# Mixer A's values are projected first, tile by tile, with the weights' rows laid out plainly

## What was changed

Three things are changed together. The values of mixer A (groups 4 and 5) are projected first, half a group for each tile, right after the tile has been turned; the queries and keys follow when all four tiles are there. The values' weights (chunk 2) are loaded third, after tiles 0 and 1 of x and ahead of tiles 2 and 3. The rows of the chunks of `w_in` are laid out as `(c p)`, so that the normalised row is written in plain order. The projections of the other mixers keep their order. `KC` is 8, `NT` is 4.

```diff
-    for i in range(NT + 1):
-        plan += [("ln1", i)] if i < NT else []
-        plan += [("hT", i - 1)] if i else []
-        plan += [("table",)] if i == 1 else []
-    plan += project(A, range(6))
+    plan = [("ln1", 0), ("ln1", 1), ("hT", 0), ("table",)]
+    for i in range(NT):
+        plan += project(A, (4 + i // 2,))[i % 2 * KC // 2:(i % 2 + 1) * KC // 2]
+        plan += [("ln1", i + 2)] if i + 2 < NT else []
+        plan += [("hT", i + 1)] if i + 1 < NT else []
+    plan += project(A, range(4))
...
-        win_d = w_in[0].rearrange("(p c) n -> p c n", c=KC)
+        win_d = w_in[0].rearrange("(c p) n -> p c n", p=P)
...
+            def load_in(g):
+                wide = g == 11
+                sp.dma_start(fv if wide else ring[:, g, :].rearrange("p (c n) -> p c n", c=KC),
+                             win_d[:, :, g * GW:(g + 1) * GW + H * wide]).then_inc(s_win[g], 16)
+
             for i in range(NT):
                 sp.dma_start(xo[:, i, :], x[0, i * P:(i + 1) * P, :]).then_inc(s_xin[i], 16)
                 if i == 0:
                     sp.dma_start(lnb[:], ln1.to_broadcast([P, D])).then_inc(s_ln1b, 16)
-
-            for g in range(12):
-                wide = g == 11
-                sp.dma_start(fv if wide else ring[:, g, :].rearrange("p (c n) -> p c n", c=KC),
-                             win_d[:, :, g * GW:(g + 1) * GW + H * wide]).then_inc(s_win[g], 16)
-                if g == 2:
+                if i == 1:
+                    load_in(2)
+
+            for g in (0, 1, *range(3, 12)):
+                load_in(g)
+                if g == 1:
 
                     landed(sp, ("table",), 2)
                     sp.dma_start(table_d, table_rows).then_inc(s_tabout, 16)
...
-                    if (m, g, step) == (A, 0, 0):
-                        turned(pe, ("hT", NT - 1), 2)
+                    if m == A and g >= 4 and step % (KC // 2) == 0:
+                        turned(pe, ("hT", 2 * (g - 4) + 2 * step // KC), 2)
...
-                    normalise(hrow[:, i % 2, :], xo[:, i, :], rs[:, 0, i:i + 1]).then_inc(s_hrow, 1)
+                    dve.scalar_tensor_tensor(out=hrow[:, i % 2, :], in0=xo[:, i, :], scalar=rs[:, 0, i:i + 1], in1=lnb[:],
+                                             op0=ALU.mult, op1=ALU.mult).then_inc(s_hrow, 1)
```

More of the change, by code:

```diff
@@ L56, in project @@
         return [("proj", m, g, s) for g in groups for s in range(KC)]
-    plan = []
-    for i in range(NT + 1):
-        plan += [("ln1", i)] if i < NT else []
-        plan += [("hT", i - 1)] if i else []
-        plan += [("table",)] if i == 1 else []
-    plan += project(A, range(6))
+    plan = [("ln1", 0), ("ln1", 1), ("hT", 0), ("table",)]
[4 more added lines that the diff above has]
+    plan += project(A, range(4))
     fill = {A: project(B, range(6)), B: project(C, range(6)),
```

## What the kernel has to compute

```python
def reference(x, ...):
    h = rmsnorm(x, ln1[l])
    x = x + hybrid_mixer(h, w_in[l], ...)      # attention of mixers A, B, C, D
    h2 = rmsnorm(x, ln2[l])
    x = x + hier_moe(h2, ...)                  # 32 experts, two for each token
    return rmsnorm(x, ln_f)

def hybrid_mixer(h, w_in, ...):
    proj = h @ w_in                            # (512 x 1024) @ (1024 x 3076)
    qa, ka, va, qb, kb, vb, qc, kc, vc, qd, kd, vd, zf = jnp.split(
        proj, [GROUP_W * i for i in range(1, 13)], axis=-1)     # GROUP_W = 256
    ...
```

## The kernel as it stood

| | |
|---|---|
| time of the kernel, median of 3 runs | 677.46 us |
| lowest and highest of the runs | 674.11, 677.64 us |
| span of the profiled execution (of its own time nothing further is given) | 674.3 us |
| TensorE busy (matmul) | 569.1 us, 84% |
| VectorE busy | 186.8 us, 28% |
| ScalarE busy | 142.3 us, 21% |
| GpSimd busy | 62.2 us, 9% |
| mean granted TensorE clock | 0.929 |
| HBM traffic | 232 GB/s over the span |
| TensorE's share of the chain that ended last | 70% |
| DMA's share of that chain | 17% |

### One profiled run, no edit

How to read it: one execution, slowest core, us unless ns; L and a number is a source line. 1 busy time by engine, 2 the same in 40 slices (tenths; PEclk the granted TensorE clock), 3 DMA queues, 4 the chain that set the end, 5 groups by cost and what they waited for, 6 DMA issues and landing times.

```text
span 674.3 us, 7053 instructions
## 1 busy us (share of the span) xinstructions
PE 569.1 (84%) x2560; PEld 305.9 (45%) x2560; DVE 186.8 (28%) x544; ACT 142.3 (21%) x359; POOL 62.2 (9%) x86
## 2 busy tenths in 40 slices
PE   3899999999989999899998659998787887777810
PEld 2447457754667855655655434542222222222200
DVE  3100222245553241212546631210000001010137
ACT  4200222323332340223312112121111111011013
POOL 3000000000000000000000210211111111110016
PEclk9799999999998999999998759998888889798865
DMA  9997180200025000711100658999999999999554
GB/s 304 311 320 272 63 312 1 63 0 1 0 92 221 1 1 0 286 57 64 49 14 32 243 201 334 391 418 417 418 417 417 414 415 420 404 418 389 193 219 196
DMA packets 48045, 148.14 MB, mean 220 GB/s; under 512 B 9186, under 2 KB 21474, under 8 KB 39824
## 3 DMA queue, kind: packets, MB, share of 16 engines
q1 hardware_dynamic: 39048, 138.99, 53.3%
q0 software_dynamic: 4608, 8.40, 3.3%
q10 hardware_dynamic: 4360, 0.36, 0.6%
HBM read 139.31 MB, written 16.81 MB: 232 GB/s over the span
## 4 chain that ended last, share of the span: by engine, by line
PE 70%; DMA 17%; DVE 5%; issue 3%; POOL 2%; ACT 1%; SPq 1%; POOLq 0%; DVEq 0%; ACTq 0%
PE bank_P L799 17%; DMA ring<-in_w_up_dram 14%; PE bank_S L965 13%; PE bank_P L887 9%; PE bank_P L810 6%; PE bank_O L871 4%; PE bank_S L841 4%; PE bank_T L859 3%; PE bank_P L803 2%; PE bank_O L991 2%; PE bank_P L991 2%; PE bank_T L771 1%; PE bank_P L820 1%; PE bank_P L902 1%; PE bank_T L931 1%
## 5 line engine op out<-in xcount | busy, mean ns | idle before, releaser
L965 PE MATMUL bank_S<-ring,gb 128*64 128x512 f32 x480 | 123.2, 672 | 36.4 <-issue 20.7
L799 PE MATMUL bank_P<-hT,ring 128*128 128x512 f32 x256 | 124.8, 619 | 0.7 <-ACT hT L594 0.7
L965 PEld LDWEIGHTS bank_S<-ring,gb 128*64 128x64 f32 x480 | 39.3, 153 | 118.8 <-issue 118.8
L642 ACT ACTIVATE sc<-sc,negmax 128x128 f32<-128x128 f32 (+3 forms) x80 | 44.3, 554 | 113.2 <-DVE negmax L1212 113.2
L799 PEld LDWEIGHTS bank_P<-hT,ring 128*128 128x128 f32 x256 | 45.8, 196 | 47.4 <-issue 44.9
L887 PE MATMUL bank_P<-ring,vv 128*128 128x512 f32 x128 | 61.4, 612 | 1.9 <-ACT vv L594 1.9
L1212 DVE CUSTOM_DVE_ANT_0 sc<-bank_S,gb 128x128 f32<-128x128 f32 (+3 forms) x80 | 36.4, 489 | 91.8 <-PE bank_S L841 47.8
L871 PEld LDWEIGHTS bank_O<-vv,pt 128*128 128x128 f32 x320 | 45.8, 194 | 20.6 <-issue 15.8
L1346 DVE COPY sc<-bank_S 128x256 f32<-128x256 f32 x16 | 6.8, 424 | 150.6 <-PE bank_S L973 150.6
L810 PE MATMUL bank_P<-ring,hT 128*128 128x256 f32 x192 | 46.1, 384 | 0.0
L871 PE MATMUL bank_O<-vv,pt 128*128 128x64 f32 x320 | 43.8, 268 | 2.8 <-ACT pt L594 2.8
(11 more groups left out here) (157 smaller groups left out, 491.1 us busy)
## 6 DMA issues: line engine op xcount, KB each, us to landing
ring<-in_w_down_dram SPq DMA_DIRECT2D x32, 1024.0 KB, 22.3
ring<-in_w_gate_dram SPq DMA_DIRECT2D x30, 1024.0 KB, 14.1
ring<-in_w_up_dram SPq DMA_DIRECT2D x30, 1024.0 KB, 19.1
ring<-in_w_in_dram SPq DMA_DIRECT2D x11, 1024.0 KB, 14.1
ring<-in_w_out_dram SPq DMA_DIRECT2D x4, 1024.0 KB, 8.1
y_scratch<-junk SPq DMA_DIRECT2D x1, 4096.0 KB, 16.5
ring<-y_scratch SPq DMA_DIRECT2D x8, 512.0 KB, 7.0
gb<-table_scratch SPq DMA_DIRECT2D x3, 1024.0 KB, 6.1
```

What stands on the lines that cost most here:

```text
L642: act.activation(e, e, ACT.Exp, bias=negmax[:, t:t + 1], scale=-1.0, accum_out=lsum[:, t:t + 1]).then_inc(s_exp, 1)
L799: last = pe.matmul(o[:], w[:, step, (g % 2) * P:(g % 2 + 1) * P], hT[:, step, :], start=(step == 0), stop=(step == KC - 1))
L965: last = pe.matmul(half_of(sbank[j], z), x_of(c), gate_up(b)[:, c, :, :], start=(c == 0), stop=(c == KC - 1))
```

## On the chip

The edit saved 0.64% of the run time.

| | before | after |
|---|---|---|
| median of 5 runs each | 676.55 us | 671.31 us |
| lowest and highest | 674.11, 677.64 us | 668.71, 672.30 us |
| profiled execution: span (its own time) | 674.3 us | 668.9 us (670.76 us) |
| TensorE busy (matmul) | 569.1 us, 84% | 564.4 us, 84% |
| VectorE busy | 186.8 us | 183.9 us |

The ratio is 0.9936, 95% interval 0.9911 to 0.9961: the changed kernel is faster by 0.64%, or 4.3 us of 676.55 (2.6 to 6.0 us). The two medians lie 5.24 us apart, which is within that interval; the text goes by the ratio. The forecast was 673.0 us, with a range of 669.3 to 677.0. The runs of before that gave 677.46 us as their median are three of the five here.

What follows compares the result with a forecast made beforehand. The prediction took the kernel to be bound by TensorE up to 67.7 us. Its terms summed as 1.3 + 3.2 + 1 + 0.7 - 1.5 = 4.7 us gained, giving 673.0 us, range 669.3 to 677.0.

Steps and rivals of the forecast that it cites:

- Queries and keys at full clock: Mixer A's first 64 passes, with TensorE kept busy, would take 27.6 us, not 30.76: 3.2 us gained.
- Normalising in plain order: Plain order takes 1.28 us against 1.98 permuted; only the first tile's lies on the path: 0.7 us gained.
- Waits: TensorE's waits for tiles' transposes: 3.48 us gone, three copy waits of tiles 1 to 3 added, about 1.3 us gained.
- Tile 0's values at half rate in place of later transposes: In the slow phase these values take the place of later transposes, which then run fast: about 1 us gained.
- Against it: First values wait for the table's banks and perhaps a microsecond for weights, turned tile 3 behind an eviction: 1.5 us off.
- The later stages unchanged: The projection itself, the bytes and the later stages stay as they are, so the gain reaches the end.
- The way to the other side: Values' weights land late, TensorE idles, the slow clock lasts until after 30 us, all gains eaten: about 679.5 us.

## Looking back

### Why the prediction was right, and which of its steps missed

The main cause of the measured 0.64% (ratio 0.9936, interval 0.9911 to 0.9961) is TensorE's clock. In the kernel before, TensorE idled for 2.15 us before the last tile's transposes; the granted clock was then 0.56 over the stretch from 24 to 30 us, and 64 passes of mixer A's queries and keys took 30.76 us. In the changed kernel the values fill that wait, the clock stays up, and the same passes take 27.5 us. With the order, the loads and the layout of before, and nothing but fourteen transposes of the identity in TensorE's waits, the passes took 27.73 us, mixer A's first scores started at 64.06 us (before 67.6, changed kernel 63.9; in both, 0.5 to 0.6 us of this is an input transfer that happened to land early) and the time fell by 0.58% (interval 0.28 to 0.88).

The Trainium skill, in "TensorE: Matmul & The Clock Gate", section "What's actually happening", says that a hardware monitor sets the array's clock by how busy the array has lately been, 1.2 GHz when cold and 2.4 GHz when busy. The trace agrees in that it shows two rates a factor of two apart: in the timeline of the kernel before, the weight loads of these equal passes (start us, length us) follow each other in 0.85 us up to 28.4 us and in 0.43 us from 29.25 us on, and they last 0.34 and then 0.19 us:

```profile
26.69 0.34 PEld L799 LDWEIGHTS bank_P<-hT,ring 128*128 128x128 f32 x1 [0.52 <-issue]
27.54 0.34 PEld L799 LDWEIGHTS bank_P<-hT,ring 128*128 128x128 f32 x1 [0.52 <-issue]
...
30.10 0.19 PEld L799 LDWEIGHTS bank_P<-hT,ring 128*128 128x128 f32 x1 [0.24 <-issue]
30.53 0.19 PEld L799 LDWEIGHTS bank_P<-hT,ring 128*128 128x128 f32 x1 [0.24 <-issue]
```

The steps of the forecast, against the chains of the two traces. The first scores moved from 67.68 to 63.99 us, so 3.69 us:

- Queries and keys at full clock, forecast 3.2 us: measured 3.29 (30.76 - 27.47). Right in mechanism and size.
- Normalising in plain order, forecast 0.7 us on the first tile: measured 0.69 (1.99 - 1.30 in the chains). The first transposes started 1.27 us earlier; the other 0.58 us is the gain row `lnb` landing at 7.88 instead of 8.46 us. That isn't the change's: with the waits filled in the old order, normalising also began at 7.9 us. With the layout alone the first scores came 1.35 us earlier and the ratio was 0.9979 (0.9956 to 1.0002).
- Waits, forecast 1.3 us gained: right. The waits of 3.48 us became three of 0.74 us for ScalarE's copies, which leaves 1.26 us.
- Tile 0's values at half rate in place of later transposes, forecast 1 us gained: this is the step that missed. The forecast had "tile 0's values simply run at half rate in place of later transposes, which then run fast: about 1 us gained", with no working. What the chains leave for it is a loss of about 1.7 us. Between the first transposes and the queries, transposes, table and waits took 9.47 us instead of 12.62 (3.15 gained), but the values took 17.83 us (6.67 and three times 3.72) instead of 13.81 (4.02 lost): 0.87 us lost in all. Without the waits, which the step before and the step after this one count (1.26 gained, 0.44 lost), it is 1.69 us lost. Most of the 16 passes of tile 0's values ran at half rate and lost about 3 us (6.67 - 3.72), each split of the stream of values cost another 0.3 us (3.72 against 13.81 / 4 = 3.45), and all transposes together gave back only 1.9 (busy 7.0 us before, 5.1 after). The trace of the kernel before already had this: 16 passes of 0.216 us at half rate lose 3.5 us, while two groups of transposes that go from 1.96 to 1.10 us give back 1.7.
- Against it, forecast 1.5 us lost for the table's banks, late weights and an eviction: mis-sized. The first values waited 0.44 us for the table's bank and not at all for their weights, and no tile waited behind an eviction.
- The later stages unchanged: right. The lead was 3.66 us at 350 us and 3.76 us in the last expert round. Another 1.7 us of the 5.4 us between the two profiled spans came from the clock in that last round (granted 0.62 in its first part before, 1.00 after), which also varied among the other kernels.

So 4.7 us was forecast and 3.69 us came, with 0.58 us of it from a transfer that landed early; the ratio of the whole times stands for 4.3 us. That the sum was near is partly luck: the price of the slow values was 2.7 us off to one side, and the unspent deduction (1.1 us) and the early transfer (0.6 us) lay on the other.

The way to the other side that the forecast named, the values' weights arriving late, is real, and the place of the load decides it. With them behind all of x and behind the queries' and keys' weights, TensorE idled 7.24 us, the first scores started at 70.34 us, and the kernel was 0.23% slower than before (interval 0.07 to 0.40), about 1.6 us, where the forecast had put such a case 2 us above the time of before.

What each part is worth: order and loads without the layout gave 0.9936 (0.9916 to 0.9956), the same as all together within the noise, with the first scores at 64.43 us. The old order with the layout and the filled waits gave 0.9921 (0.9897 to 0.9945), first scores at 62.65 us. The order itself thus shows no worth beyond a busy TensorE, and pays for it with values that run through the slow phase at the beginning.

### What to carry to other kernels

An idle wait of TensorE ahead of a long run of products can cost more than its own length: here 2.15 us of waiting, with shorter waits of 0.59 and 0.74 us around it, were followed by a slow stretch worth 3.3 us. The two are not in proportion: a wait of 7.24 us was followed by slow passes that cost 1.9 us (5.59 - 3.72), and three waits of 0.74 us by none. Look at the mean time of equal passes after each wait, and try a handful of idle transposes into an unused bank there; it is an experiment of a few lines that tells whether a reordering gains by its order or by the clock. When work is moved forward to fill a wait, ask at which clock it will run there, and put the transfer that it needs ahead of those that can wait: the same order with its weights queued last made the kernel slower than before.

### What the runs showed of the hardware

The slow phase at the start did not follow TensorE's idle time alone. In the changed kernel TensorE began at 9.22 us and idled only 0.44 us up to 20.5 us, and still most of the 16 passes of tile 0's values were slow: they took 6.67 us, the next tiles' 3.72, so that by an estimate some 14 of them were slow (2.95 us at 0.216 us each). After 7.24 us of idling, with the load in its old place, the same passes took less, 5.59 us, or some 9 slow ones. Why is open.

The granted clock of the windows does not show that first phase. These are two stretches of the changed kernel inside it; the clock stands ahead of the last two columns and reads 1.00, while the passes of 256 columns took 0.42 us in the mean (6.67 / 16), against 0.22 us (13.81 / 64) at full rate:

```profile
12.00:16.00 4.00, 3.56 (x9) 2.03 (x8) 1.97 (x4) 1.15 (x2) 0.74 (x2) 1.00 1.07 367
16.00:20.00 4.00, 4.00 (x11) 3.14 (x11) 0.71 (x1) 0.00 (x0) 0.00 (x0) 1.00 1.10 353
```

So the mean time of equal passes is here the surer reading of TensorE's rate. Where the column was below 1.00 in the first 36 us, as with 0.56 in the kernel before, the passes were slow too.

VectorE normalises 1024 float32 values per partition in 1.28 us in plain order, and in 1.98 us where it reads in plain order but writes each value 128 values away from the last. The Trainium skill, in "SBUF — State Buffer", section "Door 1: The DMA port swizzle", says that consecutive accesses within one 16-byte line run at full bandwidth and that crossing into a new line costs extra; a step of 128 float32 values crosses each time, and the trace agrees in direction, by 0.7 us for 1024 values. The slower form also steps through its operands in two dimensions, and no run separates this from the step of the writes.
